# The second FFN's up products as one 512-column and one 256-column matmul

**Trace summary.** The page is one execution under the profiler, slowest core; times in us unless marked ns, Lnnn a source line. Parts: engine busy times, 40 slices in busy tenths (PEclk is TensorE's granted clock), DMA queues, the critical chain, the costliest instruction groups (busy, mean ns, idle before and its releaser), DMA issues.

```text
span 1056.8 us, 17913 instructions
## 1 busy us (share of the span) xinstructions
PE 991.1 (94%) x7650; PEld 951.4 (90%) x7650; DVE 760.7 (72%) x1091; ACT 491.6 (47%) x586; POOL 14.8 (1%) x31
## 2 busy tenths in 40 slices
PE   5699999899999999969897999999998999999987
PEld 3388999899999999959797889999988999999987
DVE  4689997865868787867968967544685776666664
ACT  5554443533444544527744554232543554454552
POOL 0000000002000000000100000000000000000000
PEclk9999999996899999989999999999999999999999
DMA  9777443366564646653656665524544365555521
GB/s 339 268 245 257 136 160 120 120 197 199 166 200 160 200 160 200 160 120 87 149 121 147 147 159 120 121 81 98 142 160 160 120 199 170 190 184 175 198 82 41
DMA packets 144095, 170.59 MB, mean 161 GB/s; under 512 B 3120, under 2 KB 133440, under 8 KB 144016
## 3 DMA queue, kind: packets, MB, share of 16 engines
q1 hardware_dynamic: 142112, 165.63, 52.7%
q10 hardware_dynamic: 1200, 2.43, 0.6%
q0 software_dynamic: 704, 1.39, 0.5%
HBM read 168.37 MB, written 1.05 MB: 160 GB/s over the span
## 4 chain that ended last, share of the span: by engine, by line
PE 76%; DVE 12%; ACT 4%; DMA 3%; issue 2%; SPq 1%; DVEq 0%
PE bank L1065 21%; PE bank L1066 21%; PE bank L1067 21%; PE bank L1504 4%; DVE wlo L581 3%; ACT whi L572 2%; DMA raw<-in_w_in_dram 2%; PE bank L1365 2%; PE bank L1117 2%; PE bank L1260 1%; DVE arena L2127 1%; DMA raw<-in_w_ada_dram 1%; DVE arena L2088 1%; SPq L478 1%; DVE arena L1683 1%
## 5 line engine op out<-in xcount | busy, mean ns | idle before, releaser
L1065 PE MATMUL bank<-hhi,whi 128*128 128x256 f32 (+1 forms) x2000 | 584.8, 292 | 34.5 <-ACT hhi L622 13.8
L1066 PE MATMUL bank<-hlo,whi 128*128 128x256 f32 (+1 forms) x2000 | 577.6, 289 | 0.0
L1067 PE MATMUL bank<-hhi,wlo 128*128 128x256 f32 (+1 forms) x2000 | 577.4, 289 | 0.0
L1065 PEld LDWEIGHTS bank<-hhi,whi 128*128 128x128 f32 x2000 | 388.5, 194 | 41.7 <-issue 31.3
L581 DVE TENSOR_TENSOR wlo<-raw,whi 128x2048 fp32r<-128x2048 f32 x131 | 299.5, 2289 | 140.6 <-ACT whi L572 111.5
L1066 PEld LDWEIGHTS bank<-hlo,whi 128*128 128x128 f32 x2000 | 388.6, 194 | 3.8 <-issue 1.2
L1067 PEld LDWEIGHTS bank<-hhi,wlo 128*128 128x128 f32 x2000 | 388.2, 194 | 2.7
L572 ACT ACTIVATE whi<-raw 128x2048 fp32r<-128x2048 f32 x131 | 250.3, 1912 | 122.1 <-PE bank L1067 104.6
L2006 DVE SCALAR_TENSOR_TENSOR arena<-arena,params 128x256 f32<-128x256 f32 x176 | 71.5, 477 | 25.7 <-ACT arena L794 25.7
L2380 DVE SCALAR_TENSOR_TENSOR arena<-bank,params,arena 128x255 f32<-128x255 f32 (+1 forms) x88 | 36.3, 475 | 33.9 <-ACT arena L998 33.7
L895 ACT ACTIVATE arena<-bank 128x512 f32<-128x512 f32 x22 | 13.2, 598 | 95.7 <-PE bank L1067 95.7
(11 more groups left out here) (317 smaller groups left out, 876.8 us busy)
## 6 DMA issues: line engine op xcount, KB each, us to landing
raw<-in_w_in_dram SPq DMA_DIRECT2D x46, 1024.0 KB, 8.2
raw<-in_w_up_dram SPq DMA_DIRECT2D x44, 1024.0 KB, 5.1
raw<-in_w_down_dram SPq DMA_DIRECT2D x22, 1024.0 KB, 4.9
raw<-in_w_ada_dram SPq DMA_DIRECT2D x19, 1024.0 KB, 5.4
raw<-in_w_branch_dram SPq DMA_DIRECT2D x6, 1024.0 KB, 5.1
arena<-in_w_ada_dram SPq DMA_DIRECT2D x10, 512.0 KB, 9.0
raw<-in_w_out_dram SPq DMA_DIRECT2D x4, 1024.0 KB, 5.1
raw<-in_w_o_dram SPq DMA_DIRECT2D x4, 1024.0 KB, 5.9
```

Source lines behind the costliest of these rows:

```text
L1065: pe.matmul(o, wh, ah, start=start, stop=False, **kw)
L1066: pe.matmul(o, wh, al, start=False, stop=False, **kw)
L1067: return pe.matmul(o, wl, ah, start=False, stop=stop, **kw)
```

**Starting point.**

- time, median of 3 runs: 1055.92 us (1055.38 to 1057.38)
- profiled execution: time, span: 1058.56 us, 1056.8 us
- PE busy: 991.1 us (94%), 7650 matmuls
- DVE busy: 760.7 us (72%)
- ACT busy: 491.6 us (47%)
- granted TensorE clock, mean: 0.971 of full speed

**Reference program.**

```python
u = causal_dwconv(rmsnorm_2(x, g_ffn) @ w_up, ffn_conv_w)   # D_FF_2 = 2816, width-3 taps over tokens
u_gate, u_val = jnp.split(u, 2, axis=-1)
x = x + (jax.nn.silu(u_gate) * u_val) @ w_down
```

**Change tried.** The high and low tokens become two halves of one tensor, so that one matmul of the high weights moves both (512 columns into a whole bank); the low weights with the high tokens are added into the first half. A unit now takes two banks. ScalarE copies the second half out, VectorE adds the first to it in SBUF, and the convolution starts from that sum. The bank is freed by the sums, and `adv` now stands before the taps in VectorE's list. The gate unit's first call also runs k outermost. `squares`, `normalise`, `down` and the rest stay as they are.

```diff
-        hhi = sb("hhi", [P, 4096], F32R)
-        hlo = sb("hlo", [P, 4096], F32R)
+        hpair = sb("hpair", [P, 2, 4096], F32R)
+        hhi, hlo = hpair[:, 0], hpair[:, 1]
...
+        up_sum = slot(2).rearrange("p (w j t) -> p w j t", w=2, j=2)
+        low_half = slot(3).rearrange("p (w j t) -> p w j t", w=2, j=2)
...
+        def s_banks(u):
+            return bank[0:2] if u[1] == "g" else bank[2:4]
...
(ScalarE)
                     g_wait(f"s{w}{j}")
+                    for t, ps in enumerate(s_banks(f"s{w}{j}")):
+                        ins = act.activation(low_half[:, n, t, :], ps[:, T:2 * T], ACT.Copy)
+                    ins.then_inc(low_copied, 1)
+                    act.wait_ge(*g_done(f"s{w}{j}"))
                     for t in range(2):
                         col = par("ffn_conv", k=2 * 2 * FFT + FFT * n + 2 * j + t)
-                        ins = act.activation(acc2[:, b, n, t, :], g_bank(f"s{w}{j}")[:, T * t:T * (t + 1)], ACT.Copy,
-                                             scale=col)
+                        ins = act.activation(acc2[:, b, n, t, :], up_sum[:, n, t, :], ACT.Copy, scale=col)
                     ins.then_inc(acc2_start, 1)
                     adv(f"s{w}{j}")
-                act.wait_ge(*g_done(f"sg{j}"))
+                act.wait_ge(conv2_out, j + 1)
...
(TensorE)
+            def gemm_pair(name, g0=None):
+
+                wh, wl = w_parts(name, KT)
+                g_open(name)
+                for k, nb in ([(k, nb) for nb in range(2) for k in range(KT)] if g0 is None else
+                              [(k, nb) for k in range(KT) for nb in range(2)]):
+                    if g0 is not None:
+                        h_wait(g0, k, nb == 0)
+                    o = s_banks(name)[nb]
+                    s, c = slice(T * k, T * (k + 1)), slice(P * nb, P * (nb + 1))
+                    pe.matmul(o[:, :].rearrange("p (two t) -> p two t", two=2), wh[:, k, c], hpair[:, :, s],
+                              start=k == 0, stop=False, skip_group_check=True)
+                    ins = pe.matmul(o[:, 0:T], wl[:, k, c], hhi[:, s], start=False, stop=k == KT - 1,
+                                    skip_group_check=True)
+                ins.then_inc(g_full, 1)
...
+            pe.wait_ge(*g_done("wp3"))
             for j in range(FFT // 2):
-                gemm(f"sg{j}", T, 20 if j == 0 else None)
-                gemm(f"sa{j}", T)
+                gemm_pair(f"sg{j}", 20 if j == 0 else None)
+                gemm_pair(f"sa{j}")
...
(VectorE)
-                    ps = g_wait(f"s{w}{j}")
+                    g_wait(f"s{w}{j}")
+                    dve.wait_ge(low_copied, 2 * j + n + 1)
+                    for t, ps in enumerate(s_banks(f"s{w}{j}")):
+                        ins = dve.tensor_tensor(up_sum[:, n, t, :], ps[:, 0:T], low_half[:, n, t, :], ALU.add)
+                    ins.then_inc(g_empty["dve"], 1)
+                    adv(f"s{w}{j}")
+                    dve.wait_ge(*g_done(f"s{w}{j}"))
                     dve.wait_ge(acc2_start, 2 * j + n + 1)
...
-                                out=acc2[:, b, n, t, d:T], in0=ps[:, T * t:T * (t + 1) - d],
+                                out=acc2[:, b, n, t, d:T], in0=up_sum[:, n, t, 0:T - d],
...
-                    ins.then_inc(g_empty["dve"], 1)
-                    adv(f"s{w}{j}")
+                    if n == 0:
+                        ins.then_inc(conv2_out, 1)
+                    else:
+                        taps = mark(ins)
                 dve.wait_ge(silu2, j + 1)
-                dve.wait_ge(*g_done(f"sa{j}"))
+                dve.wait_ge(dve_step, taps)
```

More of the change, by code:

```diff
@@ L451, in build @@
         out_act, out_dve, acc2_start, silu2 = (sem(n) for n in ("out_act", "out_dve", "acc2_start", "silu2"))
-        u2_f32 = sem("u2_f32")
+        u2_f32, conv2_out = sem("u2_f32"), sem("conv2_out")
+        low_copied = sem("low_copied")
         block = ctx.enter_context(nc.Block())
```

**Effect.** Slower: a run takes 1.9% more time than it did.

The changed kernel takes 1075.87 us (median of 5 runs, 1075.35 to 1078.74), the kernel before 1056.15 us beside it: a ratio of 1.0186, 95% interval 1.0166 to 1.0206. It is 19.7 us slower. Of each kernel one execution was profiled; these two differ by 16.7 us of span (1073.5 against 1056.8).

A forecast was written before the change was run, and what follows sets the result against it. It took VectorE, waiting for ScalarE, to replace TensorE as the limit: 0.9 + 11 x 19.3 - 4.6 + 5.7 gave 214.3 us against 181.7 before, 32.6 us more. Predicted: 1088 us, range 1073 to 1099.

The forecast's parts named there:

- stops: VectorE after each addition of halves: waits for two scaled copies (0.94 us) and one whi (1.91), 2.85 us, twice per step.
- The step: One step j of the stage, 144 matmuls: VectorE's work plus waits 19.5 us, taken as 19.3, over TensorE's 17.0.
- the stretch from the end of the first gate unit to the end of the last down product: Main part of the stage: 181.7 us before, 214.3 after, 32.6 us more, all on the path.
- VectorE's own work: Per step: three wlo 6.9 us, eight taps 3.8, gated product and low part 1.4, four additions 1.7; 13.8 us.
- The time before: Kernel before, from the end of the first gate unit: 1,536 matmuls on TensorE, 181.7 us, at 118 ns each.
- The last down product: TensorE's final product at the end of the stage, after the eleven steps: put at 5.7 us.
- TensorE's saving: One 512-column matmul replaces two of 256: 9 ns less, 3.3 us over 352 products, vanishing in TensorE's waits.
- The strongest way to the other side: ScalarE's whi runs far enough ahead, TensorE stays the limit, 3.3 us are won: 1052.6 us; chance of faster 0.06.

**Why the direction was right and the size too large.**

**The main cause is an order of waits, and it was named.** The prediction said that VectorE would stand still after each addition of the two halves for two scaled copies and one high weight split of ScalarE, 2.85 us, twice per step of 256 channels, and so become the limit in TensorE's place. The trace shows stops of 2.83 and 2.84 us, and a step of 18.33 us, against the 17.07 us that TensorE needs for it where TensorE sets the pace. That this is the cause, and not the added work or the 512-column matmul, was shown by putting only the order right: with VectorE's low weight split behind the taps the kernel took 1052.4 us, with ScalarE's high split ahead of its wait for the sums 1052.1 us, against 1075.9 us as changed and 1056 to 1057 us before. Each moves one call per unit and leaves all copies, additions and matmuls in place. With three matmuls instead of the pair, in the changed order, the step stayed at 18.32 us.

The Trainium skill says on the page PSUM — Partial Sum Buffer, section "Engine vs sequencer instructions", that the queues of ScalarE and VectorE are strictly first in, first out. This trace agrees: the scaled copies for the taps (the convolution's additions) ended at 913.11, and the taps started at 917.21, behind the split that stood ahead of them.

**The step was mis-sized.** The forecast was 32.6 us more for the stretch from the end of the first gate unit to the end of the last down product; what follows says where it was off. A step was put at 19.3 us and took 18.33. The stops were right; VectorE's own work was summed from mean durations, with too little taken off for overlap. Four taps in a row take 1.66 us, not four times 0.478, and two additions 0.75, not 0.84. From the first sums to the end of the last low part of a gated product the prediction has 207.7 us (eleven steps less two weight splits that the first two steps do not have), the trace 199.3 (822.18 to 1021.48): 8.4 us too much.

**The time before was too short.** TensorE's 1,536 matmuls of this stretch in the kernel before were taken at 118 ns, from a count of 169 in 20 us. The starts lie 120 ns apart, which gives 184.3 instead of 181.7 us: 2.6 us too much difference. The count also takes in matmuls, 0.28 us long each, that reach over the window's edges.

**The last down product was too cheap.** It was put at 5.7 us. TensorE had stood still for 6.25 us ahead of it and ran its first matmuls 210 ns apart instead of 120, at a granted clock of 0.50; from its start to the addition of its result 8.2 us passed: 2.5 us too little. The price of the lower clock after TensorE's idle time was missing from the sum.

Together 32.6 - 8.4 - 2.6 + 2.5 = 24.1 us, and the stage, which begins some 34 us ahead of that stretch, did grow by 24.3 us. The measured total, 19.7 us, is lower: in the profiled executions the earlier code, which was not changed, was 6.4 us faster in the changed kernel and the later code 1.2 us. The prediction had nothing on that.

**TensorE's saving came out near, by luck, and it did not matter here.** The saving was put at 9 ns per product and 3.3 us: two matmuls of 118 ns against one of 512 columns every 227 ns. Where TensorE sets the pace, the pair shortened the stage by 3.0 us against three matmuls with the same order (215.1 against 218.1), about 7 ns per product in a step. Two errors nearly cancel: at 120 ns the same working gives 13 ns, but where the two sizes alternate a pair takes about 353 ns from start to start instead of 227 + 120. The prediction was right that the saving vanishes in the changed order: with three matmuls in the changed order the stage lasted 241.7 us, with the pair 242.2. The Trainium skill, page TensorE: Matmul & The Clock Gate, section "Wait — 56ns, not 53.3ns?", puts the fixed cost of a warm matmul at about 2.5 ns; one matmul less would save 0.9 us over 352 products by that figure, an estimate. The runs do not agree, and they decide: about 7 ns per product within a step.

**The strongest way to the other side is what both repairs brought about.** The prediction said that if the high splits ran ahead, TensorE would stay the limit and the time would be 1052.6 us. In the changed order they cannot run ahead, as each stands in ScalarE's list behind the scaled copies, which wait for VectorE's sums; with the order put right it was 1052.1 us (high split ahead of that wait) and 1052.4 us (low split behind the taps). That this is the number itself is in part luck: against the kernel before, the stage gave 2.8 and 2.4 us, and nearly all of the rest came ahead of it (5.6 and 3.3 us in the profiled executions).

**What to carry to other kernels.**

When a hand-over between two engines that work in order grows by one exchange, follow each list through the exchange, and see which unrelated work stands between its two halves: here a 1.9 us weight split waited behind a result that it did not need, and its partner waited for it, twice per step, while neither of the two was busy for more than three quarters of the time. Put ready work ahead of the wait, and work that waits for the partner behind the work that does not; here either of the two moves was enough. Compare versions by marks inside the stage as well as by totals: here a kernel with three matmuls in the changed order took 5.7 us more than the one with the pair, with a stage as long to within half a microsecond.

**What the runs showed that was not expected.**

Code that is the same in all six kernels, ahead of the stage, ran at two paces, as far as one profiled execution of each can tell. Around 540 to 560 us ScalarE waits for two transfers of `w_in`; the waits, between 535 and 565 us, in the kernel before and in the changed one:

```profile
ACT whi L572 <- DMA raw<-in_w_in_dram: 8.8, 2, 5.5
```

```profile
ACT whi L578 <- DMA raw<-in_w_in_dram: 4.4, 2, 2.8
```

The columns are us in total, times, and the longest. Both runs with three matmuls show 9.0 us, like the kernel before, and the two runs with the pair and a mended order 4.8 and 3.8, like the changed kernel. Since three matmuls with the new tensors and banks wait as long as the kernel before, the merged token tensor is not what does it. What the two groups differ in is TensorE's matmul count, 7650 in the kernel before and 7298 in the changed one, and that lies in later code. With it goes the traffic of the instruction queue (q8 on the pages of the profile): 61 packets, 1.00 MB in the three kernels with 7650 matmuls, 58 packets, 0.95 MB in the three others. Whether that is the link to transfers 250 us earlier was not tried, and the cause stays open; with 4.4 us it is part of the measured total. The other 2.0 us of the 6.4 had arisen before 535 us, where the six traces differ by up to 2.8 us, and not by these groups.
